# Seven places for the first rows and nine for the second rows in an expert-retrieval kernel's two gather rings

## The chip, the cores and the metric

The kernel runs on one core of one Trainium2 chip. The metric is device time in microseconds (us) of one launch, the median of several runs. One execution was also recorded by the hardware profiler; that execution has a time of its own, and every row below is from it.

## What is computed

One decoder layer for 1024 prompt tokens and 64 sample tokens of width 1024: two token mixers (pooling, forgetting attention), a gated merge, and then an expert retrieval (PEER) that decides most of this kernel's time. Cut to that part:

```python
def peer_chunk(xc, w_query, sub_keys, peer_u, peer_v):      # C tokens
    q = (xc @ w_query).reshape(C, PEER_HEADS, 2, D_KEY_HALF)
    s = jnp.einsum('chpd,hpnd->chpn', q, sub_keys)
    ...                                                     # top 16 of the two halves' sums: idx, softmax g
    u = peer_u[idx]                                         # 128 rows of 1024 floats a token
    a = jax.nn.gelu(jnp.einsum('cd,chkd->chk', xc, u), approximate=False)
    v = peer_v[idx]                                         # 128 rows of 1024 floats a token
    return jnp.einsum('chk,chkd->cd', g * a, v)
```

Each token picks 8 x 16 = 128 experts out of 16384. A pick has a first row (of `peer_u`), whose product with the token gives the weight, and a second row (of `peer_v`), which is added up with that weight.

## The kernel before

The tokens stand in nine tiles: eight prompt tiles of 128 tokens, and tile 4 (`S`) with the 64 sample tokens, folded to 128 partitions so that it has 64 picks instead of 128. That makes `NPK` = 1088 numbered picks; pick n of all the tile's tokens is one **slot** of the program. Two tiles (3 and 5) don't gather their second rows: in a dense pass, between slots 712 and 1086, the whole of `peer_v` is streamed through PE by 128 plain loads. So 1088 gathers fetch first rows and 832 fetch second rows; each is an indirect DMA of 128 rows of 4 KB, 512 KB in all, issued by POOL.

A gather lands in a ring. `ubuf` holds eight places of first rows and `vbuf` eight of second rows, each place 4 KB a partition (`RING` = 8). The work of a slot is:

- POOL (lines 942 to 967): for slot n it waits until the dot product of slot n - 8 has been taken (`u_used`), and gathers u(n) (L952). Then, for each second row that a table puts into this slot (`VAT[n]`, none to two of them), it waits until the ring's place has been used by PE (`v_pe`) or DVE (`v_dve`), and gathers it (L964). POOL is one queue in program order: a second row behind a first row that waits can't be issued.
- DVE: `dot(n)` (L2347) multiplies and sums u(n) in place, 128x1024 numbers; `weights` turns four of them into weights after ACT's Gelu (L1939); some of the second rows are added up on DVE (`weigh`, L2368).
- PE: the other second rows go through PE with a diagonal matrix of weights made by ACT (L1949): four matrix multiplications each (L1677).

How many second rows are taken per 32 slots is in the table `TAKEN` (from 4 to 40 by place). Second rows come at least `LAG` = 6 slots behind their first rows. Between the slots' picks every engine has the layer's other work (mixers, projections, choice of experts, dense pass), spread over the slots by a table of due slots, so the engines go through the slots together.

The waits on the landing of a gather, one semaphore a place, stand in `dot` for first rows and in the two `weigh` functions for second rows.

Of the kernel before, what the change touches and what calls it, by code (L numbers as in the profile page):

```python
# [15 lines left out]
P = 128  # L16
# [6 lines left out]
def build(nc, x_prompt, x_sample, cache_k, cache_v, cache_logf, state_pool, page_table, norm_mix_g, w_in,  # L23
# [5 lines left out]
    _, SEQ, D = x_prompt.shape  # L29
# [121 lines left out]
    ones_dram = nc.dram_tensor("ones_scratch", [4, 1024], F32, kind="Internal").ap()  # L151


    RING, LAG, GRP, RDG = 8, 6, 4, 4
    ENDS = list(itertools.accumulate(HALF if t == S else NPICK for t in range(NT + 1)))
    START = [0] + ENDS[:-1]
    NPK = ENDS[-1]
# [20 lines left out]
    VPICK = [n for n in range(NPK) if tile_of(n) in AO]  # L178
# [422 lines left out]
    NI, WIN = 4, 32  # L601
# [12 lines left out]
    VAT, VSLOT, ON_DVE, ON_PE = {}, {}, [False] * NPK, [False] * NPK  # L614
    v, target, owed = 0, 0.0, 0.0
    for n in range(NPK + LAG):
        target += TAKEN[n // WIN] / WIN
        while v < NV and len(VAT.get(n, [])) < 2 and VPICK[v] + LAG <= n and (v + 0.5 < target or latest[v] <= n):
            k = VPICK[v] - START[tile_of(VPICK[v])]
# [16 lines left out]
    with ExitStack() as top:  # L636
        def sb(name, shape, dt=F32):
            return top.enter_context(nc.sbuf_tensor(name, shape, dt))

        def sem(name):  # L640
            return top.enter_context(nc.semaphore(name))
# [60 lines left out]
        gw = sb("gw", [P, NI, NPICK])  # L702


        ubuf = sb("ubuf", [P, RING, D])
        vbuf = sb("vbuf", [P, RING, D])
        hnf = sb("hnf", [P, 2, D])
        acc = sb("acc", [P, 2, D])
        dg = sb("dg", [P, RDG, P])
# [174 lines left out]
            sem(x) for x in ("q_d", "q_c", "s_d", "s_c", "s_u", "df_d", "ge_d", "idx_d"))  # L884
        q_st = [sem("q_st0"), sem("q_st1")]
        qc_in = [sem("qc_in0"), sem("qc_in1")]
        u_in = [sem(f"u_in{k}") for k in range(RING)]
        v_in = [sem(f"v_in{k}") for k in range(RING)]
        u_used, v_pe, v_dve, gel_d, w_d, dg_d, y_d = (
            sem(x) for x in ("u_used", "v_pe", "v_dve", "gel_d", "w_d", "dg_d", "y_d"))  # L890
        hnf_in = [sem("hnf_in0"), sem("hnf_in1")]
# [18 lines left out]
        with nc.Block() as block:  # L910
            @block.gpsimd
            def _(pool):
                pool.memset(ident[:], 0.0).then_inc(c_sel, 1)
                pool.memset(identb[:], 0.0).then_inc(c_sel, 1)
                pool.memset(causal[:], 0.0).then_inc(c_sel, 1)
                pool.memset(causal8[:], 0.0).then_inc(c_sel, 1)
                pool.memset(rep_q[:], 0.0).then_inc(c_sel, 1)
                pool.memset(same_head[:], 0.0).then_inc(c_sel, 1)
                pool.memset(causalT[:], 0.0).then_inc(c_sel, 1)
                pool.wait_ge(c_sel, 7)  # L920
                for m in (ident, identb):
                    pool.affine_select(out=m[:], in_=m[:], compare_op=ALU.not_equal, fill=1.0, base=0,
                                       pattern=[[-1, P]], channel_multiplier=1).then_inc(c_sel, 1)
                for m, n in ((causal, P), (causal8, DSEQ)):
                    pool.affine_select(out=m[:], in_=m[:], compare_op=ALU.is_ge, fill=NEG, base=0,
                                       pattern=[[-1, n]], channel_multiplier=1).then_inc(c_sel, 1)
                pool.affine_select(out=causalT[:], in_=causalT[:], compare_op=ALU.is_ge, fill=NEG, base=0,
                                   pattern=[[1, P]], channel_multiplier=-1).then_inc(c_sel, 1)
                pool.affine_select(out=rep_q[:], in_=rep_q[:], compare_op=ALU.not_equal, fill=1.0, base=0,
                                   pattern=[[0, H], [-1, DSEQ]], channel_multiplier=1).then_inc(c_sel, 1)  # L930
                pool.affine_select(out=same_head[:], in_=same_head[:], compare_op=ALU.not_equal, fill=1.0,
                                   base=0, pattern=[[-1, H], [0, DSEQ]], channel_multiplier=1).then_inc(c_sel, 1)
                pool.iota(rcnt[:], pattern=[[1, 16]], base=1, channel_multiplier=0,
                          allow_small_or_imprecise_dtypes=True).then_inc(c_sel, 1)
                pool.iota(iota[:], pattern=[[1, NK]], base=0, channel_multiplier=0,
                          allow_small_or_imprecise_dtypes=True).then_inc(c_sel, 1)
                pool.iota(firsts[:, 0:WIDE], pattern=[[TOPK, WIDE]], base=0, channel_multiplier=0,
                          allow_small_or_imprecise_dtypes=True).then_inc(c_sel, 1)
                pool.iota(firsts[:, WIDE:], pattern=[[THIN, TOPK - WIDE]], base=WIDE * TOPK, channel_multiplier=0,
                          allow_small_or_imprecise_dtypes=True).then_inc(c_sel, 1)  # L940

                for n in range(NPK + LAG):
                    if n < NPK:
                        t = tile_of(n)
                        if t == S and n == START[t]:
                            pool.wait_ge(idx_d, SN[t, PH - 1] + 1)
                        elif t != S and (n - START[t]) % TOPK == 0:
                            pool.wait_ge(idx_d, SN[t, (n - START[t]) // TOPK] + 1)
                        if n >= RING:
                            pool.wait_ge(u_used, n - RING + 1)  # L950
                        k = n - START[t]
                        pool.indirect_dma_start(  # L952
                            out=ubuf[:, n % RING, :], out_offset=None, in_=peer_u[0],
                            in_offset=bass.IndirectOffsetOnAxis(ap=idx[:, t % NI, k:k + 1], axis=0),
                        ).then_inc(u_in[n % RING], 16)
                    for m in VAT.get(n, ()):
                        t, v = tile_of(m), CV[m]
                        if v >= RING:
                            if ON_DVE[VPICK[v - RING]]:
                                pool.wait_ge(v_dve, CDV[VPICK[v - RING]] + 1)  # L960
                            else:
                                pool.wait_ge(v_pe, CPE[VPICK[v - RING]] + 1)
                        k = m - START[t]
                        pool.indirect_dma_start(  # L964
                            out=vbuf[:, v % RING, :], out_offset=None, in_=peer_v[0],
                            in_offset=bass.IndirectOffsetOnAxis(ap=idx[:, t % NI, k:k + 1], axis=0),
                        ).then_inc(v_in[v % RING], 16)

            @block.sync
            def _(sp):  # L970
# [288 lines left out]
            def _(pe):  # L1259
# [409 lines left out]
                def weigh(m):  # L1669
                    t, rows, v = tile_of(m), rows_of(tile_of(m)), CV[m]  # L1670
                    first = CPE[m] == CPE[START[t]]
                    if first and t:
                        pe.wait_ge(y_d, AO[t])
                    pe.wait_ge(v_in[v % RING], 16 * (v // RING + 1))
                    pe.wait_ge(dg_d, CPE[m] + 1)
                    for half in range(2):
                        ins = pe.matmul(pY[0:rows, half, :], dg[:, CPE[m] % RDG, 0:rows],  # L1677
                                        vbuf[:, v % RING, half * 512:(half + 1) * 512],
                                        start=first, stop=(t != S and CPE[m] + 1 == CPE[ENDS[t]]))
                    ins.then_inc(v_pe, 1)  # L1680

# [282 lines left out]
            def _(dve):  # L1964
# [374 lines left out]
                def dot(n):  # L2339
                    t, q = tile_of(n), n // GRP  # L2340
                    par = t % 2
                    if n == START[t]:
                        dve.wait_ge(hnf_in[par], 16 * (t // 2 + 1) + (16 if t >= S and t % 2 == S % 2 else 0))
                    if n % GRP == 0 and q >= 2:
                        dve.wait_ge(gel_d, q - 1)
                    dve.wait_ge(u_in[n % RING], 16 * (n // RING + 1))
                    dve.tensor_tensor_reduce(ubuf[:, n % RING, :], ubuf[:, n % RING, :], hnf[:, par, :], 1.0, 0.0,  # L2347
                                             ALU.mult, ALU.add, dots[:, q % 2, n % GRP:n % GRP + 1]).then_inc(u_used, 1)

                def weights(q):  # L2350
# [5 lines left out]
                def weigh(m):  # L2356
                    t, v = tile_of(m), CV[m]
                    par, k = AO[t] % 2, m - START[t]
                    a = acc[:, par, :]
                    if CDV[m] == CDV[START[t]]:  # L2360
                        dve.wait_ge(acc_in[par], 16 * (AO[t] // 2 + 1))
                        if t == S:
                            step(dve.memset(acc[TS:P, par, :], 0.0))
                    elif CDV[m]:
                        dve.wait_ge(v_dve, CDV[m])
                    dve.wait_ge(w_d, m // GRP + 1)
                    dve.wait_ge(v_in[v % RING], 16 * (v // RING + 1))
                    dve.scalar_tensor_tensor(a, vbuf[:, v % RING, :], gw[:, t % NI, k:k + 1], a,  # L2368
                                             ALU.mult, ALU.add).then_inc(v_dve, 1)

                def rows_done(t):
# [103 lines left out]
```

## Time and profile before

| | us |
|---|---|
| median of 3 runs | 3590.32 (3587.31 to 3590.90) |
| the profiled execution's own time | 3607.92 |
| its span, first to last instruction | 3606.1 |

Of the span PE is busy 86%, DVE 73%, POOL 65%, ACT 26%. The gathers of POOL's queue moved 1006.76 MB, and the plain loads and stores 244.91 MB. A row of a view has a place in kernel.py (L952 is its line 952), an engine, an operation and the tiles it writes and reads by name.

### The profile page before, as it was taken

What the parts mean: (1) busy time and instruction counts of PE and PEld (TensorE: products, weight loads), DVE (VectorE), ACT (ScalarE), POOL (GpSimd) and SP (SyncE); (2) the same over time, 40 slices, a digit from 0 to 9 for tenths busy, and PEclk for the clock granted to TensorE, in tenths of its full rate; (3) what the DMA queues carried; (4) which work ended last, traced back from release to release, by engine and by line L of the source; (5) the groups of instructions that cost most, each with busy time, mean ns of one, the idle gap of its engine ahead of it and who ended that gap; (6) DMA issues with size and microseconds to landing.
All of it is one profiled execution on the core that took longest, in us unless ns stands there. A gap on an engine that the chain in (4) does not pass through costs nothing.

```text
span 3606.1 us, 32967 instructions
## 1 busy us (share of the span) xinstructions
PE 3088.7 (86%) x9090; PEld 1567.9 (43%) x9090; DVE 2616.6 (73%) x6264; ACT 934.3 (26%) x2285; POOL 2329.2 (65%) x1942
## 2 busy tenths in 40 slices
PE   7897697899987988988998896549998799999987
PEld 4665344467654433433443331125543345544333
DVE  2218877796678888877888898888866768854555
ACT  2112242422223331153331221126410014620000
POOL 0006543577557665878887667788777667777775
PEclk9898898767998998988999998769999999999999
DMA  6359996899999998999999999999999999999999
GB/s 153 99 157 375 371 286 209 283 376 362 372 333 387 378 398 294 330 375 320 378 381 411 399 384 367 366 355 348 350 409 409 409 408 402 351 382 409 409 409 379
DMA packets 425724, 1259.54 MB, mean 349 GB/s; under 512 B 60999, under 2 KB 106727, under 8 KB 425530
## 3 DMA queue, kind: packets, MB, share of 16 engines
q0 software_dynamic: 276480, 1006.76, 73.1%
q1 hardware_dynamic: 141125, 244.91, 20.2%
q10 hardware_dynamic: 7936, 5.77, 0.5%
q8 instruction: 74, 1.21, 0.1%
q14 instruction: 109, 0.89, 0.1%
HBM read 1229.04 MB, written 28.25 MB: 349 GB/s over the span
## 4 chain that ended last, share of the span: by engine, by line
PE 36%; DMA 21%; POOL 17%; DVE 7%; issue 7%; ACT 1%; SPq 1%; ACTq 0%; DVEq 0%; POOLq 0%
DMA vbuf<-in_peer_v_dram,idx 14%; PE pY L1677 11%; POOL ubuf L952 9%; POOL vbuf L964 8%; PE pb L1594 4%; PE pb L1302 3%; PE pb L1650 3%; PE pb L1566 3%; PE pb L1548 3%; DVE ubuf L2347 2%; PE pb L1637 2%; DMA ubuf<-in_peer_u_dram,idx 1%; PE pb L1405 1%; DMA q_scratch<-R 1%; PE pb L1521 1%
## 5 line engine op out<-in xcount | busy, mean ns | idle before, releaser
L952 POOL DMA_INDIRECT ubuf<-in_peer_u_dram,idx x1088 | 1304.7, 1199 | 894.9 <-DVE idx L2337 301.0
L2347 DVE CUSTOM_DVE_ANT_0 ubuf<-ubuf,hnf 128x1024 f32<-128x1024 f32 x1088 | 1317.5, 1222 | 381.1 <-DMA ubuf<-in_peer_u_dram,idx 375.5
L1677 PE MATMUL pY<-vbuf,dg 128*128 128x512 f32 (+1 forms) x2064 | 1062.6, 645 | 299.1 <-DMA vbuf<-in_peer_v_dram,idx 176.2
L964 POOL DMA_INDIRECT vbuf<-in_peer_v_dram,idx x832 | 1021.3, 1228 | 364.5 <-issue 231.7
L1677 PEld LDWEIGHTS pY<-vbuf,dg 128*128 128x128 f32 (+1 forms) x2064 | 374.5, 195 | 799.0 <-issue 495.3
L1650 PE MATMUL pb<-R 128*128 128x512 f32 x1024 | 461.5, 595 | 0.0
L2368 DVE SCALAR_TENSOR_TENSOR acc<-vbuf,gw,acc 128x1024 f32<-128x1024 f32 x316 | 405.4, 1283 | 66.0 <-DMA vbuf<-in_peer_v_dram,idx 59.2
L1548 PE MATMUL pb<-R 128*128 128x256 f32 (+2 forms) x1152 | 362.2, 475 | 3.4 <-DMA R<-in_w_in_dram 2.2
L1939 ACT ACTIVATE gel<-dots 128x4 f32<-128x4 f32 x272 | 55.4, 204 | 1050.8 <-DVE dots L2347 1049.4
L1650 PEld LDWEIGHTS pb<-R 128*128 128x128 f32 x1024 | 195.9, 192 | 245.6 <-issue 245.6
L1548 PEld LDWEIGHTS pb<-R 128*128 128x128 f32 x1152 | 222.7, 194 | 140.5 <-issue 95.9
L1949 ACT ACTIVATE dg<-ident,gw 128x128 f32<-128x128 f32 (+1 forms) x516 | 189.0, 384 | 351.2 <-DVE gw L2354 344.7
L1594 PE MATMUL pb<-R 128*128 128x256 f32 (+2 forms) x768 | 249.2, 479 | 8.0 <-DMA R<-in_w_query_dram 7.2
L1302 PE MATMUL pb<-R 128*128 128x512 f32 (+1 forms) x432 | 195.4, 600 | 9.9 <-DVE R L1994 9.9
L1594 PEld LDWEIGHTS pb<-R 128*128 128x128 f32 x768 | 148.1, 196 | 99.4 <-issue 67.9
L1637 PEld LDWEIGHTS pb<-R 128*128 128x128 f32 x1024 | 130.8, 193 | 76.3 <-ACT R L1918 46.3
L1637 PE MATMUL pb<-R 128*128 128x64 f32 x1024 | 134.7, 275 | 9.9 <-ACT R L1918 9.7
L1918 ACT ACTIVATE R<-R 128x64 f32<-128x64 f32 x512 | 134.3, 336 | 14.5 <-DVE R L2408 14.0
L1939 ACT ACT_TABLE_LOAD x107 | 137.3, 1283 | 2.5 <-issue 0.5
L1566 PE MATMUL pb<-R 128*128 128x512 f32 (+1 forms) x288 | 129.1, 609 | 7.6 <-DVE R L2237 7.6
L1302 PEld LDWEIGHTS pb<-R 128*128 128x128 f32 (+1 forms) x432 | 78.4, 187 | 106.3 <-issue 95.6
L1433 PE MATMUL pb<-R 67*128 67x256 f32 (+1 forms) x224 | 87.6, 510 | 17.7 <-DMA R<-c_scratch 17.7
(258 smaller groups left out, 2676.0 us busy)
## 6 DMA issues: line engine op xcount, KB each, us to landing
R<-in_peer_v_dram SPq DMA_DIRECT2D x128, 512.0 KB, 6.8
R<-in_w_in_dram SPq DMA_DIRECT2D x12, 2048.0 KB, 19.2
R<-in_w_in_dram SPq DMA_DIRECT2D x24, 1024.0 KB, 11.4
R<-in_w_query_dram SPq DMA_DIRECT2D x24, 1024.0 KB, 17.1
ubuf<-in_peer_u_dram,idx POOLq DMA_INDIRECT x1088, 8.9
vbuf<-in_peer_v_dram,idx POOLq DMA_INDIRECT x832, 9.9
R<-in_w_out_dram SPq DMA_DIRECT2D x12, 1024.0 KB, 8.3
R<-in_x_prompt_dram SPq DMA_DIRECT2D x16, 512.0 KB, 7.7
```

What stands on the lines that cost most here:

```text
L952: pool.indirect_dma_start(out=ubuf[:, n % RING, :], out_offset=None, in_=peer_u[0], in_offset=bass.IndirectOffsetOnAxis(ap=idx[:, t % NI, ...
L964: pool.indirect_dma_start(out=vbuf[:, v % RING, :], out_offset=None, in_=peer_v[0], in_offset=bass.IndirectOffsetOnAxis(ap=idx[:, t % NI, ...
L1302: ins = pe.matmul(pb[0:rows, 2 + o % 3, :], xnT(g)[:, c, cols(i)], wr[j % 2][:, c, :], start=(c == 0), stop=(c == KD - 1))
L1548: ins = pe.matmul(pb[:, out % 5, 0:N], w_four(x)[:, d % NG, kk * P:(kk + 1) * P], rhs, start=(d == 0), stop=(d == last))
L1566: ins = pe.matmul(pb[0:rows, b0 + half, :], mixedT(g)[:, c, cols(i)], w_rows(12 + c // 2)[:, c % 2, half * 512:(half + 1) * 512], start=(c ...
L1594: ins = pe.matmul(pb[:, 2 * (e % 2) + c, 0:N_[g]], w_cols(x)[:, d, c * P:(c + 1) * P], hnT(g)[:, d, :], start=(d == 0), stop=(d == KD - 1))
L1637: ins = pe.matmul(pb[:, 4, c:c + NB], oh_a[o % OHR][:, a, :], oh_b[o % OHR][:, a, :], start=True, stop=True)
L1650: ins = pe.matmul(pb[:, 2 * j + half, :], dw[j][:, b % NB, :], vr[u % VRR][:, half * 512:(half + 1) * 512], start=(b == 0), stop=(b == NK ...
L1677: ins = pe.matmul(pY[0:rows, half, :], dg[:, CPE[m] % RDG, 0:rows], vbuf[:, v % RING, half * 512:(half + 1) * 512], start=first, stop=(t ! ...
L1939: act.activation(gel[:, q % 2, :], dots[:, q % 2, :], ACT.Gelu).then_inc(gel_d, 1)
L2347: dve.tensor_tensor_reduce(ubuf[:, n % RING, :], ubuf[:, n % RING, :], hnf[:, par, :], 1.0, 0.0, ALU.mult, ALU.add, dots[:, q % 2, n % GRP ...
L2368: dve.scalar_tensor_tensor(a, vbuf[:, v % RING, :], gw[:, t % NI, k:k + 1], a, ALU.mult, ALU.add).then_inc(v_dve, 1)
```

## The change

The number of places becomes two numbers, 7 for the first rows and 9 for the second rows; together they still hold 64 KB a partition. The semaphores, the places' indices and the distances of the waits follow. No instruction is added or removed, and on all five engines the instructions stand in the same order as before.

```diff
-    RING, LAG, GRP, RDG = 8, 6, 4, 4
+    URING, VRING, LAG, GRP, RDG = 7, 9, 6, 4, 4
...
-        ubuf = sb("ubuf", [P, RING, D])
-        vbuf = sb("vbuf", [P, RING, D])
+        ubuf = sb("ubuf", [P, URING, D])
+        vbuf = sb("vbuf", [P, VRING, D])
...
-                        if n >= RING:
-                            pool.wait_ge(u_used, n - RING + 1)
+                        if n >= URING:
+                            pool.wait_ge(u_used, n - URING + 1)
...
-                        if v >= RING:
-                            if ON_DVE[VPICK[v - RING]]:
-                                pool.wait_ge(v_dve, CDV[VPICK[v - RING]] + 1)
+                        if v >= VRING:
+                            if ON_DVE[VPICK[v - VRING]]:
+                                pool.wait_ge(v_dve, CDV[VPICK[v - VRING]] + 1)
                             else:
-                                pool.wait_ge(v_pe, CPE[VPICK[v - RING]] + 1)
+                                pool.wait_ge(v_pe, CPE[VPICK[v - VRING]] + 1)
...
-                    pe.wait_ge(v_in[v % RING], 16 * (v // RING + 1))
+                    pe.wait_ge(v_in[v % VRING], 16 * (v // VRING + 1))
...
-                    dve.wait_ge(u_in[n % RING], 16 * (n // RING + 1))
+                    dve.wait_ge(u_in[n % URING], 16 * (n // URING + 1))
```

## Rows read from the trace of the kernel before

**Rows 1.** The page: span, and GB/s moved in 40 equal slices.

```profile
span 3606.1 us, 32967 instructions
GB/s 153 99 157 375 371 286 209 283 376 362 372 333 387 378 398 294 330 375 320 378 381 411 399 384 367 366 355 348 350 409 409 409 408 402 351 382 409 409 409 379
```

**Rows 2.** Stretches: busy us of each engine (x instructions), TensorE clock, DMA share, GB/s.

```profile
500.00:600.00 100.00, 87.65 (x251) 42.51 (x250) 70.75 (x221) 31.08 (x73) 36.94 (x34) 0.90 0.79 254
1500.00:1600.00 100.00, 79.39 (x195) 30.87 (x193) 77.14 (x111) 43.77 (x71) 80.50 (x65) 0.85 0.96 347
1900.00:2000.00 100.00, 73.92 (x177) 34.79 (x176) 88.00 (x133) 22.38 (x39) 71.06 (x60) 0.85 1.03 408
2200.00:2600.00 400.00, 273.54 (x954) 132.48 (x953) 339.60 (x865) 139.21 (x474) 319.75 (x263) 0.85 0.96 355
2600.00:3000.00 400.00, 358.18 (x820) 153.79 (x819) 266.80 (x596) 44.76 (x133) 287.92 (x252) 0.97 1.03 408
3000.00:3200.00 200.00, 192.10 (x813) 113.70 (x812) 172.89 (x413) 108.90 (x385) 157.87 (x131) 0.97 0.98 367
3200.00:3600.00 400.00, 364.68 (x817) 153.17 (x816) 211.37 (x322) 33.12 (x111) 279.41 (x242) 0.98 1.02 407
```

**Rows 3.** Waits of the whole span: who for whom, us, times, longest.

```profile
POOL ubuf L952 <- DVE dots L2347: 299.8, 122, 11.4
POOL vbuf L964 <- PE pY L1677: 124.6, 118, 6.9
POOL vbuf L964 <- DVE acc L2368: 8.1, 7, 2.1
```

**Rows 4.** Waits of the stretch 300 to 1500 us.

```profile
POOL ubuf L952 <- DVE dots L2347: 245.0, 82, 11.4
...
POOL vbuf L964 <- PE pY L1677: 35.6, 28, 6.9
...
DVE ubuf L2347 <- DMA ubuf<-in_peer_u_dram,idx: 4.8, 3, 3.4
```

**Rows 5.** POOL's waits of the stretch 2200 to 2600 us.

```profile
POOL ubuf L952 <- issue: 48.8, 160, 0.3
...
POOL vbuf L964 <- PE pY L1677: 4.9, 16, 0.3
```

**Rows 6.** POOL's waits of the stretch 3000 to 3200 us.

```profile
POOL vbuf L964 <- PE pY L1677: 4.0, 7, 2.2
POOL ubuf L952 <- DVE dots L2347: 0.9, 1, 0.9
```

**Rows 7.** The chain that ended last, two pieces: start us, us, what.

```profile
399.89 16.26 DMA ubuf<-in_peer_u_dram,idx
...
1513.76 10.46 POOL vbuf L964
```

**Rows 8.** POOL in order of time: start us, us, instruction, [idle before <-releaser].

```profile
1435.95 1.25 POOL L952 DMA_INDIRECT ubuf<-in_peer_u_dram,idx  x1 [0.30 <-issue]
...
1524.53 0.94 POOL L952 DMA_INDIRECT ubuf<-in_peer_u_dram,idx  x1 [0.30 <-issue]
...
2158.48 1.81 POOL L952 DMA_INDIRECT ubuf<-in_peer_u_dram,idx  x1 [0.30 <-issue]
...
3010.17 0.94 POOL L952 DMA_INDIRECT ubuf<-in_peer_u_dram,idx  x1 [0.30 <-issue]
...
3013.42 1.22 POOL L952 DMA_INDIRECT ubuf<-in_peer_u_dram,idx  x1 [0.93 <-DVE dots L2347]
```

**Rows 9.** DVE in order of time, the same columns.

```profile
1436.42 1.23 DVE L2347 CUSTOM_DVE_ANT_0 ubuf<-ubuf,hnf 128x1024 f32<-128x1024 f32 x1
...
1513.90 1.27 DVE L2368 SCALAR_TENSOR_TENSOR acc<-vbuf,gw,acc 128x1024 f32<-128x1024 f32 x1
...
1522.20 1.21 DVE L2347 CUSTOM_DVE_ANT_0 ubuf<-ubuf,hnf 128x1024 f32<-128x1024 f32 x1
...
2158.24 1.23 DVE L2347 CUSTOM_DVE_ANT_0 ubuf<-ubuf,hnf 128x1024 f32<-128x1024 f32 x1
```

**Rows 10.** First-row gathers of 1900 to 2000 us, issue to landing.

```profile
DMA to landing us min/median/max: 11.1/14.6/20.1
```

**Rows 11.** The same of 2300 to 2400 us.

```profile
DMA to landing us min/median/max: 5.3/6.1/6.7
```

**Rows 12.** The same of 3300 to 3400 us.

```profile
DMA to landing us min/median/max: 21.3/21.9/23.3
```

More of the change, by code:

```diff
@@ L886, in build @@
         qc_in = [sem("qc_in0"), sem("qc_in1")]
-        u_in = [sem(f"u_in{k}") for k in range(RING)]
-        v_in = [sem(f"v_in{k}") for k in range(RING)]
+        u_in = [sem(f"u_in{k}") for k in range(URING)]
+        v_in = [sem(f"v_in{k}") for k in range(VRING)]
         u_used, v_pe, v_dve, gel_d, w_d, dg_d, y_d = (
@@ L948, in _ @@
                             pool.wait_ge(idx_d, SN[t, (n - START[t]) // TOPK] + 1)
-                        if n >= RING:
-                            pool.wait_ge(u_used, n - RING + 1)
+                        if n >= URING:
+                            pool.wait_ge(u_used, n - URING + 1)
                         k = n - START[t]
                         pool.indirect_dma_start(
-                            out=ubuf[:, n % RING, :], out_offset=None, in_=peer_u[0],
+                            out=ubuf[:, n % URING, :], out_offset=None, in_=peer_u[0],
                             in_offset=bass.IndirectOffsetOnAxis(ap=idx[:, t % NI, k:k + 1], axis=0),
-                        ).then_inc(u_in[n % RING], 16)
+                        ).then_inc(u_in[n % URING], 16)
                     for m in VAT.get(n, ()):
                         t, v = tile_of(m), CV[m]
-                        if v >= RING:
-                            if ON_DVE[VPICK[v - RING]]:
-                                pool.wait_ge(v_dve, CDV[VPICK[v - RING]] + 1)
+                        if v >= VRING:
+                            if ON_DVE[VPICK[v - VRING]]:
+                                pool.wait_ge(v_dve, CDV[VPICK[v - VRING]] + 1)
                             else:
-                                pool.wait_ge(v_pe, CPE[VPICK[v - RING]] + 1)
+                                pool.wait_ge(v_pe, CPE[VPICK[v - VRING]] + 1)
                         k = m - START[t]
                         pool.indirect_dma_start(
-                            out=vbuf[:, v % RING, :], out_offset=None, in_=peer_v[0],
+                            out=vbuf[:, v % VRING, :], out_offset=None, in_=peer_v[0],
                             in_offset=bass.IndirectOffsetOnAxis(ap=idx[:, t % NI, k:k + 1], axis=0),
-                        ).then_inc(v_in[v % RING], 16)
+                        ).then_inc(v_in[v % VRING], 16)
             @block.sync
@@ L1677, in weigh @@
                         ins = pe.matmul(pY[0:rows, half, :], dg[:, CPE[m] % RDG, 0:rows],
-                                        vbuf[:, v % RING, half * 512:(half + 1) * 512],
+                                        vbuf[:, v % VRING, half * 512:(half + 1) * 512],
                                         start=first, stop=(t != S and CPE[m] + 1 == CPE[ENDS[t]]))
@@ L2345, in dot @@
                         dve.wait_ge(gel_d, q - 1)
-                    dve.wait_ge(u_in[n % RING], 16 * (n // RING + 1))
-                    dve.tensor_tensor_reduce(ubuf[:, n % RING, :], ubuf[:, n % RING, :], hnf[:, par, :], 1.0, 0.0,
+                    dve.wait_ge(u_in[n % URING], 16 * (n // URING + 1))
+                    dve.tensor_tensor_reduce(ubuf[:, n % URING, :], ubuf[:, n % URING, :], hnf[:, par, :], 1.0, 0.0,
                                              ALU.mult, ALU.add, dots[:, q % 2, n % GRP:n % GRP + 1]).then_inc(u_used, 1)
@@ L2366, in weigh @@
                     dve.wait_ge(w_d, m // GRP + 1)
-                    dve.wait_ge(v_in[v % RING], 16 * (v // RING + 1))
-                    dve.scalar_tensor_tensor(a, vbuf[:, v % RING, :], gw[:, t % NI, k:k + 1], a,
+                    dve.wait_ge(v_in[v % VRING], 16 * (v // VRING + 1))
+                    dve.scalar_tensor_tensor(a, vbuf[:, v % VRING, :], gw[:, t % NI, k:k + 1], a,
                                              ALU.mult, ALU.add).then_inc(v_dve, 1)
```

## Prediction, written before the changed kernel ran

> **What bounds the kernel now.** I read the page's slices first, to see where the transfers run flat out; then the table of stretches; then the waits, once for the whole span and once a stretch, to see which ring holds POOL up and whether anybody suffers from it; last, POOL and DVE in order of time at the places where one regime ends and another begins.
>
> The slices show 408 to 411 GB/s as a ceiling that is met around slice 21 and in slices 29 to 32 and 36 to 38, and less elsewhere [rows 1]. The stretches sort into three kinds [rows 2]:
>
> - *The engines' own work bounds* (300 to 1450 us but for moments, and 2000 to 2150 us). In 500 to 600 us PE is busy 87.65 us of 100 and only 254 GB/s move. POOL stands idle waiting for DVE's dots, 245.0 us of the stretch 300 to 1500 us, and DVE waits for first rows only 4.8 us there [rows 4]. A full ring costs nothing here.
> - *The DMA engines bound* (about 1850 to 1970, 2600 to 3000 and 3200 to 3600 us): 407 to 408 GB/s. A gather of 524288 bytes at 408 GB/s takes 1.285 us; landing takes 21.9 us from issue [rows 12], where it takes 6.1 us without a queue [rows 11]. So some 16 us of that is standing in a line.
> - *POOL's issuing bounds* (1500 to 1850, 2150 to 2600 and 3000 to 3200 us). In 2200 to 2600 us POOL issued 263 gathers, one per 1.52 us, at 355 GB/s, and its idle time is nearly all the 0.3 us between two instructions: 48.8 us in 160 of them before first rows, and 4.9 us in 16 before second rows [rows 2, 5]. In 3000 to 3200 us it is 131 gathers, 1.53 us each, 367 GB/s [rows 2]; waits on the rings are 4.0 + 0.9 us [rows 6].
>
> **The change part by part.** No instruction comes or goes, and all engines keep their order. Only two distances change: u(n) waits for the dot of slot n - 7 instead of n - 8, and a second row waits for the one nine earlier instead of eight.
>
> *The ninth place.* POOL waits 124.6 + 8.1 us for second-row places [rows 3]. But POOL is one queue, and in each slot the first row stands ahead of the second. Where about one second row is taken per slot, POOL can run only 7 slots ahead of DVE with seven places, and 7 slots hold 7 second rows: the eighth and ninth place are hardly used. Only where the table takes 37 or 40 second rows per 32 slots would eight places bind first (8 / 1.25 = 6.4 slots), and that is inside the DMA-bound stretches. I cost the gain of the ninth place at nothing. The cover is the first rows' ring; were it not in the way, the place would be worth one gather of lead, about 1.5 us where POOL's issuing bounds.
>
> *The seventh place, while the DMA engines bound.* The lead falls from 8 + 8 gathers to about 7 + 7. Fourteen gathers are 14 x 1.285 = 18 us of transfers, against 6.1 us that a gather needs with no line before it. In 1900 to 2000 us the rate is 408 GB/s with a median landing of 14.6 us [rows 2, 10], so a shorter line moves as much. Cost nothing. The waits will move from L964 to L952, and landings become some 2.6 us shorter.
>
> *While the engines' own work bounds.* Gathers are issued one slot later. DVE's 4.8 us of waiting [rows 4] is the row for it: there is room. One place is open: a first row issued at 399.89 us is on the chain and lands 16.26 us later [rows 7]. The seven-place ring would issue it up to a slot (two gathers, 3 us) later, or not later at all; the waits just before are short. I take 1 us.
>
> *Where a full ring ends and POOL's issuing begins to bound*, the lead counts: what POOL is behind at that moment is not made up until the end of that regime, and DMA engines stand idle that much longer. There are three such places, and a rule to price them: with seven places a first-row gather waits for the dot for which the *next* first-row gather waits now.
>
> 1. About 1440 us. The gather at 1435.95 would wait for the dot that runs from 1436.42 to 1437.65 [rows 8, 9]: 1437.7 + 0.1 - 1436.0 = 1.8 us. Against that stands a lockout of POOL. The gather of 1513.76 took 10.46 us [rows 7], where the usual is 0.94 [rows 8]: all through it DVE ran dots and weighted sums without a pause, nine of them from 1513.90 to the one that begins at 1522.20 [rows 9], and POOL went on at 1524.53. DVE stopped because it had used up every landed row. With one place fewer it has one dot and one sum less to run, 1.21 + 1.27 = 2.5 us [rows 9]. This gives back between nothing and 1.8 us (the whole loss); I take 1.3, since DVE's run is seen to end as the ring empties. Sum 0.5 us.
> 2. About 2150 us. The gather of 2158.48 would wait for the dot of 2158.24, which ends at 2159.47 [rows 8, 9]: 1.2 us with the propagation.
> 3. About 3010 us. The gather of 3010.17 would start at 3013.42, when the next does now: 3.25 us later. That next one idled 0.93 us, 0.63 more than the issue gap, and that is taken up [rows 8]: 2.6 us. After it POOL runs to 3200 us nearly without waits [rows 6].
>
> Sum: 1 + 0.5 + 1.2 + 2.6 = 5.3 us. On the profiled execution: 3607.92 + 5.3 = 3613.2 (span 3606.1 + 5.3 = 3611.4). The median of the runs stands 17.6 us lower; the stretches are the same, so 3590.3 + 5.3 = 3595.6, rounded 3596.
>
> On the lockout there is a rule. The Trainium skill ("SBUF — State Buffer", Who interferes with whom) says that a DVE instruction with two SBUF inputs contends with a GpSimd instruction that reads SBUF, not with one that only writes it, and infers that descriptor generation needs the write interface. By that rule DVE's runs would not hold back a gather, and the sum would be 6.6 instead of 5.3. The 10.46 us row speaks against the rule here, and the measured row decides.
>
> **The rivals.**
>
> *Gain: shorter lockouts and more second rows in hand.* Before about 1850 us several gathers of POOL are stretched as at 1513.76. If each run of DVE work that starts with a full ring ends one dot and one sum earlier, and there are three such (2.5 us each), 7.5 us come back; and if the ninth place gives one gather of lead at each of the three changes of regime (3 x 1.5 = 4.5) instead of the loss of 4.3 that I have there after the lockout, the time is 3590.3 + 1 - 7.5 - 4.5 = 3579; with half of each 3585. For it: 132.7 us of waits on second-row places [rows 3]. Against it: the queue's order, by which the first row waits first. Chance 0.15, taken at 3582.
>
> *Slower than forecast: DVE starves in the first 1500 us.* There DVE is held by other engines, then works down the landed rows in a burst. Seven rows cover a burst of one dot less, and the next first row is then a landing away. It decides where the slack of a gather is under one slot, some 3 us. The 82 waits of POOL on dots [rows 4] show how often bursts come. If each twentieth opens a gap on the path of 3 us, it is 4 x 3 = 12 us: 3590.3 + 5.3 + 12 = 3607.6. Against it: only 4.8 us of DVE's waits in 1200 us [rows 4], and PE is the busy engine there. Chance 0.12.
>
> *The sum is right but nothing gives back, and small things add.* The lockout does not shorten (+1.3), and a full slot, 2 gathers x 1.52 = 3.0 us, is lost at each of the three changes: 3590.3 + 1 + 9.1 = 3600.4. Chance 0.18.
>
> *Nothing to see.* Consumers' slack eats the lead at 1440 and 2150 us, and only the third change costs: 3590.3 + 2.6 = 3593. Chance 0.20.
>
> **How the numbers follow.** The forecast has the rest, 0.35. Two per mille of 3590 is 7.2 us, about what a measurement of this kernel can tell from no change, so "same" is 3583.1 to 3597.5. The forecast puts 0.27 of its 0.35 there and 0.08 above; nothing-to-see all 0.20; the gain 0.04 of 0.15 there and 0.11 below; the two slower cases none (0.12 + 0.18 above), though the full-slot case at 3600 may fall short and gives 0.04 back to same. Same 0.55, slower 0.34, faster 0.11. The range takes in the gain's 3582 and the starving case's 3607.6: 3582 to 3607.
>
> **What would show it.** Right: waits of POOL for dots grow well over 299.8 us while those for second-row places fall from 132.7 us to under 50; landing in 3300 to 3400 us near 19 us instead of 21.9, at the same 409 GB/s; DVE's waits for first rows in 300 to 1500 us stay under 15 us; the regimes' boundaries move later by 1 us, then 2, 3, and 5. Wrong: a rate under 405 GB/s in the stretches from 2600 and 3200 us, which would say that fourteen gathers don't keep the DMA engines fed; second-row waits that stay, which would say that the first ring isn't the tighter one; or a 1513-like gather that shrinks by far more or grows.

## The result, and the profile after

| | before | seven and nine |
|---|---|---|
| median of 42 runs, us | 3590.96 | 3602.37 |
| lowest to highest | 3576.11 to 3603.83 | 3582.13 to 3616.38 |
| ratio to before | | 1.0023, 95% interval 1.0013 to 1.0033 |

The change makes the kernel slower, by 8.3 us if one goes by the ratio, which is that of the means (4.7 to 11.8), by 11.4 us between the medians. The forecast was 3596, slower by 5 to 6 us. The sign is right and 5.3 us lies inside the interval, near its lower end; against the middle values the size is short by a third to a half, and the term that was short is named below.

The two profiled executions point the other way: the span after is 3597.0 us, before it was 3606.1 us [rows 1]. Single executions of one program spread over 28 to 34 us here, so no stretch may be priced by subtracting these two traces. What they can show is *which wait* is there and how long a single instruction or landing is. First POOL's waits of the whole span of the changed kernel (who for whom: us, times, longest):

```profile
POOL ubuf L952 <- DVE dots L2347: 400.3, 190, 9.8
...
POOL vbuf L964 <- PE pY L1677: 16.0, 39, 3.8
POOL vbuf L964 <- DVE acc L2368: 1.2, 2, 0.9
```

They answer to [rows 3]: the waits on second-row places, 132.7 us, are down to 17.2 (forecast: under 50), and those on first-row places are up by 100.5 us. The first rows' ring is the one that holds POOL now, as forecast.

The stretches of the changed kernel, in the columns of [rows 2]:

```profile
1900.00:2000.00 100.00, 79.40 (x193) 37.24 (x192) 85.29 (x128) 23.04 (x40) 75.17 (x62) 0.86 1.03 405
2200.00:2600.00 400.00, 273.40 (x960) 135.45 (x959) 332.31 (x850) 135.33 (x464) 317.71 (x261) 0.87 0.95 351
2600.00:3000.00 400.00, 355.43 (x830) 153.78 (x829) 268.85 (x604) 47.62 (x143) 292.32 (x248) 0.98 1.03 409
3000.00:3200.00 200.00, 192.16 (x804) 112.93 (x803) 170.20 (x393) 106.77 (x376) 158.81 (x131) 0.98 0.97 363
3200.00:3600.00 400.00, 355.37 (x793) 149.26 (x792) 207.81 (x314) 32.92 (x110) 286.06 (x236) 0.98 1.00 399
3300.00:3500.00 200.00, 184.16 (x418) 77.43 (x416) 107.65 (x164) 16.08 (x54) 152.73 (x124) 1.00 1.03 409
```

In the middle of the DMA-bound part the rate is what it was, 409 GB/s in 2600 to 3000 us. The stretch from 3200 us has 399 GB/s, under the 405 that the prediction named as a sign of being wrong. But this execution ends at 3597.0 us, inside the stretch, with its last transfers before that; in 3300 to 3500 us it moves 409 GB/s, as the kernel before does there. So the sign is not met. The landing of a first-row gather of 3300 to 3400 us, against [rows 12]:

```profile
DMA to landing us min/median/max: 19.6/20.5/21.3
```

20.5 us instead of 21.9: a shorter line at the same rate. It is 1.4 us shorter, where the prediction had 2.6 (near 19 us). Fourteen to fifteen gathers ahead keep the DMA engines fed.

What was forecast to be small is not quite: the waits of the stretch 300 to 1500 us, against [rows 4]:

```profile
POOL ubuf L952 <- DVE dots L2347: 282.2, 101, 9.8
...
PE pY L1677 <- DMA vbuf<-in_peer_v_dram,idx: 23.7, 8, 5.8
...
DVE ubuf L2347 <- DMA ubuf<-in_peer_u_dram,idx: 10.9, 9, 3.2
```

DVE's waits for first rows went from 4.8 us in 3 to 10.9 us in 9 (forecast: under 15), and PE's for second rows from 8.0 us in 3 to 23.7 us in 8, which the forecast did not look at. In the kernel before:

```profile
PE pY L1677 <- DMA vbuf<-in_peer_v_dram,idx: 8.0, 3, 3.8
```

The forecast's last sign, boundaries of the regimes that move later by 1, 2, 3 and 5 us, can't be read from two executions that differ by more than that.

### The profile page after: what moved, and what is told of

It is laid out like the page before. It is cut to its first block, busy times and chain, and to the rows that moved or that the text cites. A ratio compares the mean times of both kernels' runs of the same rounds, so it can differ in the third digit from the quotient of the medians.

```text
span 3597.0 us, 32967 instructions
## 1 busy us (share of the span) xinstructions
PE 3078.3 (86%) x9090; PEld 1563.4 (43%) x9090; DVE 2616.8 (73%) x6264; ACT 935.9 (26%) x2285; POOL 2349.2 (65%) x1942
## 4 chain that ended last, share of the span: by engine, by line
PE 31%; POOL 26%; DMA 23%; issue 9%; DVE 7%; SPq 3%; ACT 1%; ACTq 0%; DVEq 0%; POOLq 0%
POOL ubuf L952 14%; POOL vbuf L964 11%; DMA ubuf<-in_peer_u_dram,idx 9%; PE pY L1677 8%; DMA vbuf<-in_peer_v_dram,idx 6%; PE pb L1302 5%; PE pb L1548 4%; PE pb L1566 3%; DVE ubuf L2347 2%; PE pb L1594 2%; DMA q_scratch<-R 2%; PE pb L1637 1%; PE pb L1405 1%; DMA R<-in_w_in_dram 1%; DMA R<-c_scratch 1%
## 5 line engine op out<-in xcount | busy, mean ns | idle before, releaser
L952 POOL DMA_INDIRECT ubuf<-in_peer_u_dram,idx x1088 | 1343.1, 1234 | 970.9 <-DVE dots L2347 400.3
L2347 DVE CUSTOM_DVE_ANT_0 ubuf<-ubuf,hnf 128x1024 f32<-128x1024 f32 x1088 | 1318.8, 1222 | 408.0 <-DMA ubuf<-in_peer_u_dram,idx 400.3
L964 POOL DMA_INDIRECT vbuf<-in_peer_v_dram,idx x832 | 1002.9, 1205 | 258.2 <-issue 241.0
```

Source lines behind the costliest of these rows:

```text
L952: pool.indirect_dma_start(out=ubuf[:, n % URING, :], out_offset=None, in_=peer_u[0], in_offset=bass.IndirectOffsetOnAxis(ap=idx[:, t % NI, ...
L964: pool.indirect_dma_start(out=vbuf[:, v % VRING, :], out_offset=None, in_=peer_v[0], in_offset=bass.IndirectOffsetOnAxis(ap=idx[:, t % NI, ...
L2347: dve.tensor_tensor_reduce(ubuf[:, n % URING, :], ubuf[:, n % URING, :], hnf[:, par, :], 1.0, 0.0, ALU.mult, ALU.add, dots[:, q % 2, n % G ...
```

## The experiments

Each ratio is to the kernel before, from runs on the same chip; 0.001 is 3.6 us. First the sizes of the two rings.

**Seven and eight.** The ninth second-row place is taken away again.

```diff
-    URING, VRING, LAG, GRP, RDG = 7, 9, 6, 4, 4
+    URING, VRING, LAG, GRP, RDG = 7, 8, 6, 4, 4
```

> Seven places for first rows and eight for second rows: the ninth place of the change is taken away again. Theory (only the lost seventh-to-eighth first-row place counts; the ninth second-row place is hardly used): the same as the change, 1.001 to 1.004 of the kernel before, POOL's waits on PE for second-row places stay under 50 us. Rival (the ninth place gives something back, so the change is a balance of two effects): 2 us or more slower than the change, about 1.005 of the kernel before, and waits on second-row places near 130 us.

Measured: 1.0028 (1.0015 to 1.0041), against 1.0023 (1.0013 to 1.0033) with nine. POOL's waits in its profile:

```profile
POOL ubuf L952 <- DVE dots L2347: 412.7, 193, 12.6
...
POOL vbuf L964 <- PE pY L1677: 32.5, 46, 5.5
POOL vbuf L964 <- DVE acc L2368: 2.3, 2, 2.0
```

Even with eight places the second rows hold POOL only 34.8 us, once first rows have seven. The ninth place gives nothing that can be measured, and as far as these runs can tell the whole change comes down to "seven first-row places instead of eight". The two losses differ by 1.8 us and the half widths of their intervals are 4.7 and 3.6 us, 5.9 together (the root of the sum of squares), so a gain from the ninth place of some 7 us is not ruled out.

**Nine and seven**, the other way.

```diff
-    URING, VRING, LAG, GRP, RDG = 7, 9, 6, 4, 4
+    URING, VRING, LAG, GRP, RDG = 9, 7, 6, 4, 4
```

> Nine places for first rows and seven for second rows: the step of the change the other way. Theory (where a slot takes about one second row the smaller ring sets the lead, whichever it is): slower too, by 3 to 9 us, 1.001 to 1.0025, now with POOL's waits on PE's second rows over 250 us and those on DVE's dots under 200 us. Rival (first rows are the ones that matter, by DVE's bursts): faster than the kernel before by 3 to 8 us, 0.998 to 0.999.

Measured: 1.0050 (1.0031 to 1.0070), 18 us slower, more than either theory gave. POOL's waits:

```profile
POOL ubuf L952 <- DVE dots L2347: 252.3, 90, 12.5
POOL vbuf L964 <- PE pY L1677: 191.9, 131, 11.3
POOL vbuf L964 <- DVE acc L2368: 21.8, 13, 7.4
```

The sign is the theory's, by which the smaller ring sets the lead, whichever it is, and the rival (a gain) is out. But the waits moved less than written (213.7 us on second rows, not over 250; 252.3 on dots, not under 200): the ring of nine still held POOL longer than the ring of seven, so the smaller ring is not alone in setting the lead here. And the loss is twice the upper end. Why seven second-row places cost more than seven first-row places was not taken apart.

**Six and ten**, the change's step twice.

```diff
-    URING, VRING, LAG, GRP, RDG = 7, 9, 6, 4, 4
+    URING, VRING, LAG, GRP, RDG = 6, 10, 6, 4, 4
```

> Six and ten places: the step of the change made twice. Theory (a loss of lead of one slot at each place where a full ring gives way to POOL's issuing): about twice the change's loss, 12 to 20 us, 1.0035 to 1.0055; the stretches 2700 to 2900 and 3300 to 3500 us still move 409 GB/s, since 12 gathers are 15.4 us of transfers against 6.1 us without a line. Rival (the rings must keep the DMA engines fed and fourteen is near the edge): a rate under 400 GB/s there and 30 us or more, 1.008 and up.

Measured: 1.0028 (1.0014 to 1.0041). The doubled loss did not come; the expected 1.0035 lies inside the interval, the expected upper end well outside. The rate did hold, which settles the rival:

```profile
2700.00:2900.00 200.00, 166.18 (x363) 70.39 (x364) 140.20 (x267) 17.50 (x55) 144.22 (x121) 0.95 1.03 409
3300.00:3500.00 200.00, 184.55 (x417) 77.95 (x416) 105.35 (x160) 15.83 (x53) 150.00 (x124) 0.99 1.03 409
```

Twelve gathers ahead still move 409 GB/s.

A first-row place less costs something, then; the next question is where. For that both rings keep eight places and only POOL's wait is made stricter in a range of slots. In these kernels every line behind L950 is one further down (L953 is L952 of before, L2348 is L2347).

**Seven slots back, up to slot 420.**

```diff
                         if n >= RING:
-                            pool.wait_ge(u_used, n - RING + 1)
+                            back = 7 if 8 <= n < 420 else RING
+                            pool.wait_ge(u_used, n - back + 1)
```

> The rings keep eight and eight places, but up to slot 420 (about 1620 us) POOL waits for the dot of seven slots earlier instead of eight before it gathers a first row; from slot 420 on it is the kernel before. Theory as forecast: only the losses near 400 and 1440 us are left, 1.5 us (to 2.8 without the shorter lockout), ratio within 0.0008 of 1. Rival (DVE starves in the first 1500 us): most of the change's loss is here, 6 us or more, ratio 1.0017 and up.

Measured: 1.0019 (1.0006 to 1.0033), 6.8 us. The interval, 2.2 to 11.8 us, leaves out the forecast's 1.5 us and takes in its 2.8 only near the lower end. It is the rival's number; whether it is also the rival's mechanism is looked at below.

**Seven slots back, from slot 420.** The same edit with `420 <= n < 1088`.

> Eight and eight places, but from slot 420 to the end POOL waits for the dot of seven slots earlier; before that it is the kernel before. The complement of the run with seven up to slot 420, which lost 7.0 us. Theory (forecast's second and third place, 1.2 + 2.6 us, or a quarter to a third of the 8.2 and 4.7 us that four slots cost): 3 to 5 us, 1.0008 to 1.0014. Rival (the whole loss of the change lies before slot 420): within 0.0006 of 1.

Measured: 1.0012 (0.9997 to 1.0026), 4.3 us, where the forecast's second and third place had 1.2 + 2.6 = 3.8. The interval takes in zero and 9 us, so this experiment alone shows no loss; the next two show that there is a mechanism for one. Early and late add up to 11.1 us, the whole change measured 8.3 (4.7 to 11.8).

To see the places themselves, the step was made larger. **Four slots back, just ahead of the second place**, slots 584 to 605:

```diff
-                            pool.wait_ge(u_used, n - RING + 1)
+                            back = 4 if 584 <= n < 606 else RING
+                            pool.wait_ge(u_used, n - back + 1)
```

> Eight and eight places, but in slots 584 to 605 (about 2090 to 2170 us), just ahead of the place where POOL's issuing begins to bound, POOL waits for the dot of four slots earlier. Theory (lead lost at the end of a full ring is lost for good): three to four slots of about 3 us less some slack, 6 to 10 us, 1.0017 to 1.0028. Rival (the lead is made up again, and the change's loss has another cause): within 0.0008 of 1.

Measured: 1.0021 (1.0005 to 1.0037), 7.5 us. The traces have this place more finely than the times do, since the 22 slots from the dot of slot 584 to that of slot 606 hardly scatter: they take 53.4 to 53.5 us in all eight traces in which POOL may be eight slots ahead there. With four back it is 64.4 us. With one slot less, it is 56.5 us in the changed kernel and again with seven back from slot 420, 3.0 us more (54.8 in seven and eight); with six and ten it is 60.5.

The same **just ahead of the third place**, `4 if 886 <= n < 908`:

> Eight and eight places, but in slots 886 to 907 (about 2960 to 3020 us), just ahead of POOL's issuing bounding again, POOL waits for the dot of four slots earlier. Theory: 6 to 10 us, 1.0017 to 1.0028, and slots 896 to 992 take about 300 us instead of 291. Rival (lead is not what counts at this place, since twice the loss of lead cost no more than once): within 0.0008 of 1.

Measured: 1.0017 (1.0003 to 1.0032), 6.1 us. Here one can watch it in the trace. DVE in order of time, the dots of slots 896 and 928, before:

```profile
2993.07 1.23 DVE L2347 CUSTOM_DVE_ANT_0 ubuf<-ubuf,hnf 128x1024 f32<-128x1024 f32 x1 [1.28 <-DMA ubuf<-in_peer_u_dram,idx]
...
3087.23 1.22 DVE L2347 CUSTOM_DVE_ANT_0 ubuf<-ubuf,hnf 128x1024 f32<-128x1024 f32 x1
```

and with four slots back:

```profile
2976.73 1.23 DVE L2348 CUSTOM_DVE_ANT_0 ubuf<-ubuf,hnf 128x1024 f32<-128x1024 f32 x1 [1.25 <-DMA ubuf<-in_peer_u_dram,idx]
...
3077.19 1.22 DVE L2348 CUSTOM_DVE_ANT_0 ubuf<-ubuf,hnf 128x1024 f32<-128x1024 f32 x1
```

The 32 slots take 94.16 us before and 100.46 us with the edit, 6.3 us more; in the traces of the twelve other kernels of this study they took 93.7 to 95.7 us. From slot 896 to 992 it is 297.5 us instead of 290.9; about 300 was expected. And this is who waits in 3000 to 3200 us, before:

```profile
DVE ubuf L2347 <- DMA ubuf<-in_peer_u_dram,idx: 7.8, 5, 2.7
...
PE pY L1677 <- DMA vbuf<-in_peer_v_dram,idx: 1.6, 2, 0.9
```

and with four slots back:

```profile
DVE ubuf L2348 <- DMA ubuf<-in_peer_u_dram,idx: 15.3, 13, 3.8
...
PE pY L1678 <- DMA vbuf<-in_peer_v_dram,idx: 6.7, 5, 2.2
```

POOL meanwhile has no wait of note (2.4 us on second-row places, none on dots): it issues without a pause and can't make up what it is behind. This is the forecast's mechanism, shown. A quarter of the enlarged step is 1.6 us here (2.6 in the sum) and 1.9 at the second place (1.2 in the sum), but a quarter is not the price of one slot: at the second place the traces have 3.0 us for one slot and 10.9 for four. At the third, slots 896 to 992 take 287.5 to 290.9 us in the eight traces with eight slots there, 291.9 to 294.3 in the three with seven and 297.5 with four back. By that one slot costs 2 to 5 us against the mean of the eight, 289.7, and the 2.6 of the sum is not refuted.

**Four slots back in the middle of a DMA-bound stretch**, `4 if 826 <= n < 848`:

> Eight and eight places, but in slots 826 to 847 (about 2760 to 2830 us, in the middle of a stretch where the DMA engines bound) POOL waits for the dot of four slots earlier. Theory (8 gathers ahead are 10 us of transfers against 6.1 us of landing without a line; afterwards the lead is rebuilt before the stretch ends): within 0.0008 of 1, 2700 to 2900 us still near 409 GB/s. Rival (a shorter line costs bandwidth): 1.0015 and up, and under 400 GB/s there.

Measured: 0.9996 (0.9980 to 1.0011). No loss that can be measured; the interval ends at 3.9 us. Slots 826 to 886 take 198.1 us, as in the kernel before (198.0 to 199.2 in the other traces). The rate of 2700 to 2900 us:

```profile
2700.00:2900.00 200.00, 165.38 (x369) 70.23 (x368) 136.32 (x250) 19.06 (x56) 139.16 (x121) 0.96 1.03 409
```

The same cut costs 6 us sixty slots later and nothing here. In the second half of the kernel, lead has a price at the point where it stops being rebuilt.

That left the larger, early part. **Five slots back where the engines' own work bounds**, slots 64 to 319:

```diff
-                            pool.wait_ge(u_used, n - RING + 1)
+                            back = 5 if 64 <= n < 320 else RING
+                            pool.wait_ge(u_used, n - back + 1)
```

> Eight and eight places, but in slots 64 to 319 (about 470 to 1300 us, where the engines' own work bounds) POOL waits for the dot of five slots earlier instead of eight, three times the change's step. The forecast's theory (slack hides it there): ratio within 0.001 of 1. Rival (DVE runs short of first rows in bursts, and the loss of the kernel with seven only up to slot 420 lies here): 8 us or more, 1.0022 and up, and DVE's waits for first rows in 500 to 1300 us grow to 30 us or more.

Measured: 1.0073 (1.0049 to 1.0096), 26 us slower. Here the theory fell for a step of three: this stretch is not immune. **Six slots back**, the same slots:

> Eight and eight places, but in slots 64 to 319 POOL waits for the dot of six slots earlier, twice the change's step where five cost 26.7 us (1.0073). New theory (each slot of distance taken away uncovers more gathers than the one before; DVE's waits for first rows in 500 to 1300 us were 1.4 us with eight, 3.9 with seven, 13.7 in the kernel with six everywhere, 31.7 with five): 6 to 14 us, 1.0017 to 1.004, and DVE's waits there 10 to 20 us. Rival (a loss in proportion to the distance): 17 us or more, 1.005.

Measured: 1.0037 (1.0022 to 1.0052), 13 us. Two slots cost 13 us and three 26; a straight line through nought and 26 gives 17 for two, which is inside the interval, so the two ratios by themselves don't tell a line from a curve. DVE's waits for first rows in 500 to 1300 us do. With eight places:

```profile
DVE ubuf L2347 <- DMA ubuf<-in_peer_u_dram,idx: 1.4, 2, 0.9
```

with seven (the changed kernel):

```profile
DVE ubuf L2347 <- DMA ubuf<-in_peer_u_dram,idx: 3.9, 6, 1.1
```

with six back in these slots:

```profile
DVE ubuf L2348 <- DMA ubuf<-in_peer_u_dram,idx: 13.5, 19, 1.5
```

and with five:

```profile
DVE ubuf L2348 <- DMA ubuf<-in_peer_u_dram,idx: 31.7, 39, 2.5
DVE acc L2369 <- DMA vbuf<-in_peer_v_dram,idx: 16.1, 17, 2.6
...
PE pY L1678 <- DMA vbuf<-in_peer_v_dram,idx: 10.4, 6, 4.1
```

3.9, 13.5, 31.7 us: from seven down, each slot taken away uncovers more gathers than the one before. The first step, 1.4 to 3.9, shows nothing: in the six other traces with eight slots in this stretch the same wait is 2.4 to 7.2 us, and in the two others with seven 3.2 and 3.5. So one slot less leaves no mark on DVE here. None of these waits is long, 0.9 to 2.5 us for first rows; it is their number that grows. Second rows join in, since they stand behind the first rows in POOL's queue: each is gathered later as well.

**Five slots back at the start**, slots 8 to 63, and **from 320 to 419**, which takes in the change of regime near 1440 us:

> Eight and eight places, but in slots 8 to 63 (about 300 to 470 us) POOL waits for the dot of five slots earlier. PE's waits for second rows in 300 to 500 us were 7.2 us with eight and 22.7 to 25.9 with seven or six. Theory (POOL's lead at the start is on the chain at 399.89 us): 6 to 12 us, 1.0017 to 1.0033. Rival (PE waits there, but slot 64 is reached at the same time, as in the profiles with seven places to within 4 us): within 0.001 of 1.

Measured: 1.0032 (1.0018 to 1.0046), 11.5 us. Who waits in 300 to 500 us, with eight places:

```profile
PE pY L1677 <- DMA vbuf<-in_peer_v_dram,idx: 7.2, 2, 3.8
...
DVE ubuf L2347 <- DMA ubuf<-in_peer_u_dram,idx: 3.4, 1, 3.4
```

with seven (the changed kernel):

```profile
PE pY L1677 <- DMA vbuf<-in_peer_v_dram,idx: 22.7, 7, 5.8
...
DVE ubuf L2347 <- DMA ubuf<-in_peer_u_dram,idx: 7.0, 3, 3.2
```

and with five back:

```profile
PE pY L1678 <- DMA vbuf<-in_peer_v_dram,idx: 25.2, 11, 6.3
...
DVE ubuf L2348 <- DMA ubuf<-in_peer_u_dram,idx: 10.7, 7, 4.0
```

Here one slot does leave its mark, and mostly on PE, whose second rows stand behind the first rows in POOL's queue. All eight traces with eight and eight places and no stricter wait in these slots have 6.9 to 7.7 us for PE and 3.1 to 3.8 for DVE; all three with seven have 22.7 to 23.0 and 7.0 to 7.2. How much of it reaches the end of the kernel the traces don't tell: from the dot of slot 8 to that of slot 64 it is 153.0 to 157.2 us with eight, 154.3, 154.6 and 157.2 with seven, and 158.1 with five back.

> Eight and eight places, but in slots 320 to 419 (about 1300 to 1630 us) POOL waits for the dot of five slots earlier; it takes in the change of regime near 1440 us. Theory (lead lost where POOL's issuing begins to bound; at the next such places four slots gave 8.2 and 4.7 us): 5 to 10 us, 1.0014 to 1.0028. Rival (shorter lockouts of POOL by DVE's runs give it back): within 0.001 of 1.

Measured: 1.0011 (0.9998 to 1.0023), 4.0 us, between the two theories, and not to be told from zero. The start is dear, the first change of regime is less so. A likely reason, not shown by itself, is the gather that POOL took 10.46 us for [rows 7]. In the changed kernel, POOL in order of time:

```profile
1501.41 0.94 POOL L964 DMA_INDIRECT vbuf<-in_peer_v_dram,idx  x1 [0.30 <-issue]
1502.66 8.12 POOL L952 DMA_INDIRECT ubuf<-in_peer_u_dram,idx  x1 [0.30 <-issue]
1511.08 0.94 POOL L964 DMA_INDIRECT vbuf<-in_peer_v_dram,idx  x1 [0.30 <-issue]
```

It is 2.34 us shorter, where the forecast had one dot and one sum, 2.5 us. DVE's run is indeed shorter by just these: three dots and three sums instead of four and four (the prediction counted nine; it is eight, and a multiplication of 0.14 us between them). Nor is it the scatter of one execution: the longest gather in 1480 to 1530 us is 10.46 or 10.47 us in all eight traces with eight and eight places and no stricter wait there, 8.12 us in both with seven first-row places and either nine second-row places or the stricter wait, 6.99 with seven and eight and 4.64 with six and ten.

## Why the forecast was right, and where it was short

Point by point, by the forecast's steps:

- *The ninth place gives nothing.* As far as it can be told: seven and eight is 1.0028, seven and nine 1.0023, and the intervals overlap over most of their width.
- *Seven places cost nothing where the DMA engines bound.* Right, and shown twice: 409 GB/s with seven and with six, and no measurable loss from four slots back in the middle (0.9996).
- *While the engines' own work bounds, gathers one slot later cost nothing but 1 us near 400 us.* This is the step that failed. The runs show a loss of 6.8 us (2.2 to 11.8) for seven slots back up to slot 420, where the sum had 1 + 0.5. The forecast read DVE's 4.8 us of waits [rows 4] as room. That row tells that the eighth place covers nearly everything, not that a seventh would: it is the end of a curve that was seen at one point, and a wait shows only the gathers whose slack, the time from landing to use, is already gone. It is also a row of DVE alone. Where a single slot leaves a mark, at the start, it is PE that waits, 22.7 us instead of 7.2 in 300 to 500 us, and PE's waits for second rows are in no term of the sum; the 1 us near 400 us was the term for this place. The rival "DVE starves in the first 1500 us" had 12 us on top of the sum, and about half of that came. Its mechanism is shown for two and three slots less in slots 64 to 319, where DVE's waits grow to 13.5 and 31.7 us; for one slot it is not, since those waits stay within the scatter of the kernels with eight. Through which wait the 6.8 us reach the end is therefore open.
- *The first change of regime, 0.5 us.* The lockout shrank by 2.34 us (2.5 forecast), as forecast; the 1.8 us against it, and whether the 2.34 us come back at all, were not seen by themselves. Three slots less lead there cost 4.0 us, some 1.3 for one, with an interval that takes in zero.
- *The second and third change of regime, 1.2 + 2.6 us.* Mechanism shown by the two runs with four slots back; the sum of the two, 3.8, against 4.3 measured (interval -1.1 to 9.3) and about 1.9 + 1.6 = 3.5 by a quarter of the enlarged steps. By the traces the second place has 3.0 us for one slot and was put too low, and the third 2 to 5 us. So the total is borne out within a wide interval, by two terms of which one was too low.

With the early term at 6.8 instead of 1.5 the forecast's sum would have been 10.6 us, against 8.3 (4.7 to 11.8). The interval holds both 5.3 and 10.6, so that the time alone came out near the forecast says little for its early term.

Two things stay open. Six and ten should have lost more than seven and nine, and six slots back in slots 64 to 319 alone lost 13 us; yet six and ten as a whole measured 10 us (5 to 15). The intervals overlap, so it may be scatter; or ten second-row places and the shorter lockout (4.64 us instead of 8.12) give something back, which no run took apart. And how the early 6.8 us are split between slots 8 to 63 and 64 to 319 was not measured with a step of one: the enlarged steps say 11.5 us for three slots at the start, 13 and 26 us for two and three behind it, while the waits with one slot less have changed at the start only.

No variant beat eight and eight: on either side of it the kernel gets slower.

## What to carry to other kernels

When a ring is made smaller, don't price it by one consumer's waits with the old size: those count only what is already uncovered, and a queue that fills two rings delays both consumers. Look at the slack of the single transfers, landing to use, of all consumers. An estimate shows how far that goes: take three traces with eight slots in 64 to 319 and all landings recorded, and put each first-row gather behind the dot of n - 7, n - 6 or n - 5, with everything else left in place. Then 0 to 0.6, 16 to 19 and 79 to 81 us of DVE's time are uncovered. The waits for first rows measured in 500 to 1300 us were 3.9, 13.5 and 31.7. So slack gives the shape of the curve, nearly nothing for one slot and then steeply more, but too much for three, and it would not have given the 6.8 us either. The estimate leaves out second rows and the start.

Look also at the places where the producer stops being held by the ring and begins to be the bound; there a slot of lead is lost for good, while in a stretch that is bound by bandwidth no loss could be measured. Where two rings are filled by one queue in turn and each slot takes about one entry of each, as here, places moved from one to the other bring nothing that could be measured.

## What was not expected of the hardware

**DVE's runs hold POOL's gathers back by their whole length.** A gather whose instruction usually takes 0.94 us took 10.46 us beside an unbroken run of dots and weighted sums [rows 7, 9], in all eight traces with the same ring there, 8.12 us when one place fewer made that run shorter, and with five slots back in slots 320 to 419 no instruction of POOL in 1485 to 1530 us took over 1.96 us. The ring's size thus acts on the speed of POOL itself, not only on when it may issue.

**The TensorE clock differs between executions of nearly the same program at the same place.** Stretch 800 to 900 us, first of the kernel before, then of the one with four slots back in the middle, which is the same program up to slot 826 (the columns of [rows 2]):

```profile
800.00:900.00 100.00, 98.21 (x370) 72.62 (x369) 72.51 (x141) 21.41 (x35) 71.90 (x51) 0.70 0.99 361
```

```profile
800.00:900.00 100.00, 95.96 (x398) 70.69 (x397) 74.85 (x141) 23.33 (x37) 76.38 (x53) 0.81 1.01 386
```

The granted clock is 0.70 in one and 0.81 in the other, a mean of the two levels 1.2 and 2.4 GHz, and PE is busy 96 to 98 us of the 100 in both. This is likely a source, not shown to be the only one, of the 28 us over which runs of one program spread; with that spread a loss of 8 us needed 42 runs, and enlarged steps told more than small ones.
